# S5 core on 64 columns of the array with the imaginary state unsummed, and sparse attention's pairs begun at the first turned heads

## The edit

In the S5 core the sum for the imaginary state is no longer formed: PE multiplies the two addends by the same matrix and sums them in PSUM. The drive's matmuls are split into two of 64 stationary columns each, and the turn of the output uses all 128 rows with 64 columns. In sparse attention the scores of pairs 0 and 1 come right behind the turns of the first two head groups. The compressed scores and their softmax move between later pairs, the fillers behind the first two pairs' scores and before the compressed scores (16 matmuls) are gone, the pair values of the first tile open their own bank, the gate is computed as 1 / (1 + exp(-x)), with the exponential on ACT and the rest on DVE, and weight conversions and PSUM copies are spread in another way. ACT copies the first job of every other pair in the first tile, and in the second tile the first jobs of all but pairs 10 and 13.

```diff
--- before.py
+++ after.py
@@ -850,9 +850,9 @@
             pe_chunk(pe, f"memv{l}", after={2 * f + 2: lambda f=f: pe_mix_lift(pe, l, [f]) for f in range(KT // 2)})
             pe_heads(pe, f"memk{l}", lambda t, i: mk_nat[:, t, i * P:(i + 1) * P], MEM_H, P, [f"memk{l}.nat1"])
 
-        def pe_heads(pe, tag, src, n, width, ready, busy={}):
-
-            for a in range(n // 2):
+        def pe_heads(pe, tag, src, n, width, ready, busy={}, pairs=None):
+
+            for a in range(n // 2) if pairs is None else pairs:
                 if a in busy:
                     b = take(pe, "T", f"{tag}.hb{a}")
                     pe_busy(pe, b, busy[a])
@@ -2063,8 +2063,6 @@
                     nc.gpsimd.tensor_tensor(o[:, :, :, 1:NC4], z, w, ALU.mult).then_inc(*done("s5_pool", f"s5.p{q}.{i}"))
                 pool.wait_ge(*when(f"s5.p{q}.0"))
                 pool.wait_ge(*when(f"s5.p{q}.1"))
-                nc.gpsimd.tensor_tensor(c[:, 1, :, 1:NC4], c[:, 1, :, 1:NC4], s[:, 0, :, 1:NC4], ALU.add
-                                        ).then_inc(*done("s5_pool", f"s5.xi{q}"))
                 nc.gpsimd.tensor_tensor(c[:, 0, :, 1:NC4], c[:, 0, :, 1:NC4], s[:, 1, :, 1:NC4], ALU.subtract
                                         ).then_inc(*done("s5_pool", f"s5.x{q}"))
             pool.wait_ge(*when(f"s5.x{KT - 1}"))
@@ -2081,8 +2079,6 @@
                 nc.vector.tensor_tensor(o[:, :, :, 1:NC4], z, w, ALU.mult).then_inc(*done("s5_dve", f"s5.p{q}.{i}"))
             dve.wait_ge(*when(f"s5.p{q}.0"))
             dve.wait_ge(*when(f"s5.p{q}.1"))
-            nc.vector.tensor_tensor(c[:, 1, :, 1:NC4], c[:, 1, :, 1:NC4], s[:, 0, :, 1:NC4], ALU.add
-                                    ).then_inc(*done("s5_dve", f"s5.xi{q}"))
             nc.vector.tensor_tensor(c[:, 0, :, 1:NC4], c[:, 0, :, 1:NC4], s[:, 1, :, 1:NC4], ALU.subtract
                                     ).then_inc(*done("s5_dve", f"s5.x{q}"))
 
@@ -2307,8 +2303,10 @@
                 pe.wait_ge(*when(f"s5.us{q}"))
                 for i in range(2):
                     for j in range(4):
-                        last = nc.tensor.matmul(psum[:, b, i * 256 + j * NC4:i * 256 + (j + 1) * NC4], s5_E[:, 4 * q + j, i, :], u4[q][j],
-                                                start=True, stop=True)
+                        for x in range(2):
+                            half = slice(STATE * x, STATE * x + STATE)
+                            last = nc.tensor.matmul(psum[half, b, i * 256 + j * NC4:i * 256 + (j + 1) * NC4],
+                                                    s5_E[:, 4 * q + j, i, half], u4[q][j], start=True, stop=True)
                 last.then_inc(*done("s5_pe", f"s5.bu{q}"))
 
             def y_turn(q):
@@ -2317,8 +2315,8 @@
                 for r in range(L4):
                     for x in range(2):
                         half = slice(NC4 * x, NC4 * x + NC4)
-                        last = nc.tensor.matmul(psum[half, b, r * NC4:(r + 1) * NC4], y_chunk[q][half, r * NC4:(r + 1) * NC4],
-                                                ident[half, half], start=True, stop=True)
+                        last = nc.tensor.matmul(psum[half, b, r * NC4:(r + 1) * NC4], y_chunk[q][:, r * NC4:(r + 1) * NC4],
+                                                ident[:, half], start=True, stop=True)
                 last.then_inc(*done("s5_pe", f"s5.yt{q}"))
 
             for q in range(2):
@@ -2335,7 +2333,8 @@
                 if q == 0:
                     ahead = take(pe, "A", "s5.yb1")
                     pe_busy(pe, ahead, 4)
-                for label, x, i in ((f"s5.xi{q}", by_cos[q % 2][:, 1], 1), (f"s5.x{q}", by_cos[q % 2][:, 0], 0)):
+                for label, x, i in ((f"s5.p{q}.0", by_cos[q % 2][:, 1], 1), (f"s5.p{q}.1", by_sin[q][:, 0], 1),
+                                    (f"s5.x{q}", by_cos[q % 2][:, 0], 0)):
                     pe.wait_ge(*when(label))
                     for j in BY_HALF:
                         last = nc.tensor.matmul(y[j // 2][:, :, j % 2, :], x[:, j, :], s5_D[:, 4 * q + j, i, :],
@@ -2853,12 +2852,15 @@
             return pair_t[j % 4][:, 0:2 * pair_keys(j // 2) // P, :]
 
         def copied_by_act(j):
-            return j % 2 == 0
+            p = j // 2
+            return j % 2 == 0 and (p % 2 == 0 if PAIRS[p][0] == 0 else p not in (10, 13))
 
         def pe_pair_scores(pe, p):
             (t, a), nk = PAIRS[p], pair_keys(p)
             for i in range(2):
                 take(pe, "S", f"nsa.sm.s{p}.{i}")
+            if t == 0 and a % 2 == 0:
+                pe.wait_ge(*when(f"nsa.qT{a // 2}"))
             for i in range(2):
                 r = slice(HD * i, HD * i + HD)
                 last = nc.tensor.matmul(psum[:, pools["S"][i], 0:2 * nk].rearrange("p (b k) -> p b k", b=2),
@@ -2885,7 +2887,7 @@
                         last = nc.tensor.matmul(
                             psum[HD * i:HD * i + HD, o_banks[t][a // 4], (a % 4) * P:(a % 4 + 1) * P],
                             vn[:, kb, j % 2, HD * (a // 2):HD * (a // 2) + HD], job_turned(j)[:, i * nb + kb, :],
-                            start=False, stop=True, skip_group_check=True)
+                            start=(t == 0 and a % 4 == 0 and j % 2 == 0 and kb == 0), stop=True, skip_group_check=True)
             last.then_inc(*done("softmax_pe", f"nsa.sm.pv{p}"))
 
         def dve_pair_max(dve, p):
@@ -2940,11 +2942,11 @@
 
         PAIRS_AHEAD = 2
 
-        def pe_pairs(pe, o_banks, between, waiting):
+        def pe_pairs(pe, o_banks, between, first):
             n, m = len(PAIRS), PAIRS_AHEAD
             for p in range(m):
                 pe_pair_scores(pe, p)
-                waiting[p]()
+                first[p]()
             for p in range(n):
                 if p + m < n:
                     pe_pair_scores(pe, p + m)
@@ -2957,8 +2959,6 @@
 
         def act_pairs(act, between):
             n, m = len(PAIRS), PAIRS_AHEAD
-            for p in range(m):
-                act_pair_exp(act, p)
             for p in range(n):
                 if p + m < n:
                     act_pair_exp(act, p + m)
@@ -2970,17 +2970,15 @@
 
         def dve_pairs(dve, between):
             n, m = len(PAIRS), PAIRS_AHEAD
-            for p in range(m):
-                dve_pair_max(dve, p)
             for j in range(2 * m - 1):
                 dve_pair_sum(dve, j)
             for p in range(n):
                 if p in between:
                     between[p]()
+                if p + m < n:
+                    dve_pair_max(dve, p + m)
                 if p + 1 < n:
                     dve_pair_sum(dve, 2 * p + 3)
-                if p + m < n:
-                    dve_pair_max(dve, p + m)
                 for j in (2 * p, 2 * p + 1):
                     if not copied_by_act(j):
                         pair_copy(dve, "dve", j)
@@ -2997,12 +2995,13 @@
             pe_chunk(pe, "qg.0", lifted="qx", after={2: lambda: pe_lift(pe, "qx", nat(h), KT, h_ready("ff2"), pairs=[2, 3])})
             pe_chunk(pe, "qg.1")
             pe_chunk(pe, "qg.2")
-            pe_heads(pe, "nsa.q", lambda t, i: q_nat2[:, t, i * P:(i + 1) * P], NH // 2, P,
-                     lambda a: [f"nsa.qn{a}"], busy={3: 3})
-
-            for t in range(T):
-                b = take(pe, "T", f"cmp.scores{t}")
-                pe_busy(pe, b, 2)
+            heads = lambda pairs, busy={}: pe_heads(pe, "nsa.q", lambda t, i: q_nat2[:, t, i * P:(i + 1) * P], NH // 2, P,
+                                                    lambda a: [f"nsa.qn{a}"], busy=busy, pairs=pairs)
+            heads([0, 1])
+            o_banks = [[take(pe, "A", f"nsa.o0{x}") for x in range(2)], [0, 1]]
+
+            def compressed_scores(t):
+                b = o_banks[1][t] = take(pe, "A", f"cmp.scores{t}")
                 if t == 0:
                     pe.wait_ge(*when("nsa.qT3"))
                     pe.wait_ge(*when("cmp.kT1"))
@@ -3011,11 +3010,12 @@
                     last = nc.tensor.matmul(o[:, :, 0:n_blocks(t)], qT[:, a, t * P:(t + 1) * P],
                                             kcTz[:, :, NCMP * (a // 2):NCMP * (a // 2) + n_blocks(t)], start=True, stop=True)
                 last.then_inc(*done("cmp_pe", f"cmp.s{t}"))
-            o_banks = [[take(pe, "A", f"nsa.o{t}{x}") for x in range(2)] for t in range(T)]
+
             def compressed_turn():
                 for t in range(T):
                     pe.wait_ge(*when(f"cmp.p{t}"))
-                    b = take(pe, "T", f"cmp.ptb{t}")
+                    b = o_banks[1][t]
+                    free_bank(pe, b, f"cmp.ptb{t}")
                     for x in range(2):
                         last = nc.tensor.transpose(psum[:, b, x * P:(x + 1) * P],
                                                    xc[:, t, 8 * x:8 * x + 8, :].rearrange("p h c -> p (h c)"), ident[:])
@@ -3025,14 +3025,16 @@
                 pe.wait_ge(*when("cmp.pT1"))
                 pe.wait_ge(*when("cmp.vc1"))
 
+                for x in range(2):
```

(74 more changed lines are left out.)

## What the kernel has to compute

```python
def _s5_mixer(u, ...):                       # 64 groups of 16 channels, state of 64
    ...
    bu_re = jnp.einsum('bsgh,gph->bsgp', ug, bb_re)
    bu_im = jnp.einsum('bsgh,gph->bsgp', ug, bb_im)
    ...
    _, _, x_re, x_im = lax.associative_scan(combine, (la_re, la_im, bu_re, bu_im), axis=1)
    y = (jnp.einsum('bsgp,ghp->bsgh', x_re, c_re) - jnp.einsum('bsgp,ghp->bsgh', x_im, c_im)
         + d_skip * ug)
    y = jax.nn.gelu(y.reshape(bsz, seq, D_MODEL))
    return y * jax.nn.sigmoid(y @ w_glu)

def _nsa_mixer(u, kv, w_qg, q_norm, w_o, rel_bias):
    qg = u @ w_qg
    q = _rmsnorm(qg[..., :N_HEADS * HEAD_DIM].reshape(...), q_norm)
    gates = jax.nn.sigmoid(qg[..., N_HEADS * HEAD_DIM:].reshape(...))
    o_cmp, p_slc = _compressed_branch(q, k_cmp, v_cmp, rel_bias)
    ...
    o_slc = _selected_branch(q, k_slc, v_slc, idx, rel_bias)
    o_win = _window_branch(q, k_win, v_win, rel_bias)
    o = gates[..., 0:1] * o_cmp + gates[..., 1:2] * o_slc + gates[..., 2:3] * o_win
    return o.reshape(bsz, seq, D_MODEL) @ w_o
```

## Where the time went without the edit

| | |
|---|---|
| median of 3 runs | 1417.92 us (1417.42 to 1420.69) |
| the profiled execution | 1416.95 us, span 1415.2 us |
| busy PE / DVE / ACT / POOL | 97% / 59% / 57% / 24% |
| granted TensorE clock, mean | 0.996 |
| S5 core | about 620 to 661.6 us of the span |
| sparse attention, head turns to output projection | 1137.5 to 1202.5 us of the span |

### Profiler output for the unedited kernel

How to read it: one execution, slowest core, us unless ns; L and a number is a source line. 1 busy time by engine, 2 the same in 40 slices (tenths; PEclk the granted TensorE clock), 3 DMA queues, 4 the chain that set the end, 5 groups by cost and what they waited for, 6 DMA issues and landing times.

```text
span 1415.2 us, 22091 instructions
## 1 busy us (share of the span) xinstructions
PE 1373.9 (97%) x7351; PEld 1140.7 (81%) x7351; DVE 830.8 (59%) x1334; ACT 801.4 (57%) x1325; POOL 345.4 (24%) x405
## 2 busy tenths in 40 slices
PE   7999999999999999989999999999999988999998
PEld 6888878898787888878788888888888865888887
DVE  6547765456667566557755555645555666565553
ACT  7768466585775454454744445765444557554442
POOL 2011000013259999968200000010000026000000
PEclk9999999999999999999999999999999999999999
DMA  9641635531467555224965664586656410475561
GB/s 337 191 130 46 223 120 160 175 112 58 168 149 223 179 164 155 84 60 130 270 206 182 192 189 147 185 170 217 185 187 190 127 60 17 134 223 183 188 193 45
DMA packets 170864, 224.75 MB, mean 159 GB/s; under 512 B 14865, under 2 KB 114273, under 8 KB 170785
## 3 DMA queue, kind: packets, MB, share of 16 engines
q1 hardware_dynamic: 167888, 217.18, 48.7%
q0 software_dynamic: 2320, 6.18, 2.5%
q10 hardware_dynamic: 576, 0.35, 0.1%
HBM read 221.16 MB, written 1.44 MB: 157 GB/s over the span
## 4 chain that ended last, share of the span: by engine, by line
PE 48%; DVE 3%; POOL 2%; ACT 2%; issue 1%; ACTq 0%; POOLq 0%; DVEq 0%
PE psum L1638 12%; PE psum L1626 8%; PE psum L1628 8%; PE psum L1627 8%; PE psum L392 2%; PE psum L394 2%; PE psum L393 2%; PE psum L1665 1%; ACT w_hi L332 1%; POOL arena L2063 1%; PE psum L2685 1%; PE psum L2864 1%; PE psum L2875 1%; DVE w_lo L340 1%; PE psum L418 1%
## 5 line engine op out<-in xcount | busy, mean ns | idle before, releaser
L1844 DVE TENSOR_TENSOR w_lo<-w_raw,w_hi 128x1024 fp32r<-128x1024 f32 x216 | 281.4, 1306 | 272.9 <-ACT w_hi L1764 272.6
L1764 ACT ACTIVATE w_hi<-w_raw 128x1024 fp32r<-128x1024 f32 x216 | 228.7, 1060 | 306.6 <-PE psum L1628 217.1
L340 DVE TENSOR_TENSOR w_lo<-w_raw,w_hi 128x1024 fp32r<-128x1024 f32 (+5 forms) x191 | 228.6, 1223 | 115.9 <-ACT w_hi L332 114.6
L1626 PE MATMUL psum<-w_hi,x_hi 128*128 128x512 f32 x704 | 280.2, 398 | 1.3 <-ACT arena L2771 0.5
L1628 PE MATMUL psum<-w_hi,x_lo 128*128 128x512 f32 x704 | 274.9, 390 | 0.0
L1627 PE MATMUL psum<-w_lo,x_hi 128*128 128x512 f32 x704 | 274.2, 389 | 0.0
L332 ACT ACTIVATE w_hi<-w_raw 128x1024 fp32r<-128x1024 f32 (+5 forms) x191 | 192.8, 1038 | 98.4 <-PE psum L394 56.7
L392 PE MATMUL psum<-w_hi,x_hi 128*128 128x512 f32 (+6 forms) x608 | 230.2, 379 | 1.2 <-DVE w_lo L340 0.6
L394 PE MATMUL psum<-w_hi,x_lo 128*128 128x512 f32 (+6 forms) x608 | 225.5, 371 | 0.0
L393 PE MATMUL psum<-w_lo,x_hi 128*128 128x512 f32 (+6 forms) x608 | 225.1, 370 | 0.0
L1626 PEld LDWEIGHTS psum<-w_hi,x_hi 128*128 128x128 f32 x704 | 132.3, 188 | 28.5 <-issue 1.5
(11 more groups left out here) (435 smaller groups left out, 1737.9 us busy)
## 6 DMA issues: line engine op xcount, KB each, us to landing
w_raw<-in_ffn_w_in SPq DMA_DIRECT2D x352, 256.0 KB, 3.2
w_raw<-in_ffn_w_out SPq DMA_DIRECT2D x176, 256.0 KB, 2.8
w_raw<-in_w_in SPq DMA_DIRECT2D x88, 256.0 KB, 3.6
w_raw<-in_w_out SPq DMA_DIRECT2D x32, 256.0 KB, 3.9
w_raw<-in_w_kv SPq DMA_DIRECT2D x24, 256.0 KB, 2.9
w_raw<-in_mem_wk SPq DMA_DIRECT2D x16, 256.0 KB, 5.2
w_raw<-in_mem_wv SPq DMA_DIRECT2D x16, 256.0 KB, 5.1
w_raw<-in_mem_wq SPq DMA_DIRECT2D x16, 256.0 KB, 6.4
```

Source lines behind the costliest of these rows:

```text
L340: nc.vector.tensor_tensor(w_lo[:, s, 0:size(u)], w_raw[:, s, 0:size(u)], w_hi[:, s, 0:size(u)].bitcast(F32), ALU.subtract).then_inc(lo_rea ...
L1626: nc.tensor.matmul(o, xh, whi, start=(kt == 0), stop=False)
L1764: nc.scalar.activation(w_hi[:, s, :], w_raw[:, s, :], ACT.Copy).then_inc(hi_ready, 1)
L1844: nc.vector.tensor_tensor(w_lo[:, s, :], w_raw[:, s, :], w_hi[:, s, :].bitcast(F32), ALU.subtract).then_inc(lo_ready, 1)
```

## Forecast, written ahead of the run

The prediction took POOL, PE and DVE, each near 4.16 us per slice, to bound the S5 core and PE to bound sparse attention. Savings of 0.5 and 6.5 us, about 7 us together, gave 1411.0 us, range 1404 to 1419.

## On the chip

Faster: a run takes 0.69% less time than it did.

The changed kernel takes 1407.94 us, the median of 3 runs (1407.54 to 1408.01), against 1417.92 us before. The ratio is 0.9931, 95% interval 0.9911 to 0.9952: faster by 7 to 13 us.

What follows compares the result with a forecast made beforehand.

Steps and rivals of the forecast that it cites:

- 0.5 us less in the S5 core: S5 core: PE and DVE keep their periods, so only the last slice's sum is saved, within 2 us either way.
- 6.5 us less in sparse attention: Sparse attention: first turn 10.5 us earlier, less 3.6 us of moved compressed scores and 0.5 us of new waits.
- PE's period, its time per slice of 128 channels, would stay near 4.2 us: S5 core: a shorter drive on PE, 1.4 to 1.6 us, against about 0.55 us more output matmuls per slice.
- another form's 43 ns per record: S5 drive on PE: cost per instruction from the nearest form, 64 columns with 64 moving, 5.5/128, for 32 instructions.
- the prediction's case for a slower kernel: S5 core: at 69 ns per 64-column instruction, drive 2.2 us, turn 1.1 us, time 1424 us; chance of slower 0.11.
- DVE's period would stay there too: S5 core: DVE's scans, like PE's work, keep a period near 4.2 us per slice.
- only the last slice's sum, about 0.5 us, comes back: S5 core: of the imaginary sums taken off POOL, 0.72 us per slice, only the last one shortens the time.
- the first pair's probabilities are turned 10 to 11 us earlier: Sparse attention on PE: the first pair's turn moves from 1154.12 to near 1143.5.
- The first exponential, forecast some 6 us earlier: Sparse attention: with the first turned heads there before 1137.5, the first exponentials can begin some 6 us earlier.
- 3.6 us of compressed scores move between the pairs and cost 0.5 us of new waits: Sparse attention: compressed scores and softmax are moved, not removed; 3.6 us and 0.5 us are subtracted from the 10.5 us.
- the second tile's pairs keep their pace: Sparse attention: the second tile's pairs already fill PE, so their pace does not change.

## Review

### Why the range of the prediction held although its terms did not

The forecast was 1411 us, 7 us less, made of 0.5 us less in the S5 core and 6.5 us less in sparse attention. The kernel became 10 us faster by the medians (1417.92 to 1407.94 us), 9.2 us in the traced spans, made of 5.75 us ahead of sparse attention and 3.4 us within it. The direction and the range held; both terms were mis-sized, one too small and one too large, and the errors cancelled in part. That part of the hit is luck.

**The main cause: two engines were full at once in the S5 core, and the change relieved both.** Before, in 20 us of the core PE was busy 19.48 us and POOL 19.28 us. Taking POOL's sum away alone left the time as it was (ratio 0.9997, 0.9988 to 1.0007), and PE was then busy 20.00 of 20 us. The 64 columns alone gave 1.7 us (ratio 0.9988, 0.9979 to 0.9998). Both together, with sparse attention as before, gave 5.2 us by the medians (1412.25 against 1417.45 us; by the ratio 2.4 to 5.7 us). By these times alone the surplus over 1.7 and 0.3 us is not far from the noise; the traces show it clearly. POOL's work in the core, first product to last difference, took 29.96 us before, 27.89 us without the sum, 29.80 us with the columns and 24.35 us with both, and sparse attention began 0.35, 1.14 and 6.93 us earlier, in this order. So most of what each part is worth shows only with the other in place. The trace with both parts is of the fastest of seven runs, 1.8 us below their median; in the changed kernel sparse attention began 5.75 us earlier.

**The forecast that PE's period, its time per slice of 128 channels, would stay near 4.2 us: wrong.** It set the drive, PE's matmuls for the state inputs, at 1.4 to 1.6 us from another form's 43 ns per record, and added 0.55 us of output matmuls. The drive measured 1.10 us for 32 records, 34 ns each, down from 2.00 us for 16. The turn of the output took 0.63 us after 0.68 us, where the prediction's case for a slower kernel had 1.1 us. The period fell from 4.16 to 3.50 us, with the output matmuls in it. The Trainium skill, "TensorEngine Tiling (Array Packing)", section "Key Properties", says that different tiles can load weights and multiply in parallel; the trace agrees, since weight loads of 138 ns and matmuls of 223 ns, 32 of each, lie within 1.10 us. Before, 16 loads of 192 ns and 16 matmuls of 275 ns lay within 2.00 us, so there was overlap then too, but less.

**The forecast that DVE's period would stay there too: wrong.** Before, DVE waited 0.54 us for the drive in a slice, a sign that it had room. Over the stretch it was busy 17.80 of 20 us, so about 3.7 us of each 4.16 us slice. And part of that was no work: the scaling of a later slice's input took 1.22 or 1.23 us in two of its four runs inside the core and 0.53 and 0.59 us in the others. In the changed kernel it takes 0.52 to 0.55 us in three of four, and with the S5 part alone in all four, 0.53 to 0.57 us; DVE then runs at 17.96 of 18 us, at the shorter period. With the columns alone it took 1.22 or 1.23 us in three of four, and DVE was busy 20.00 of 20 us, so there the third engine was full as well.

**The forecast that only the last slice's sum, about 0.5 us, comes back: wrong.** From its first product to its last difference POOL takes 25.53 us instead of 29.96 us. With the shorter drives ahead of the loop the last difference ends 6.85 us earlier (649.56 against 656.40 us), of which 5.75 us arrive at sparse attention. The rest is probably lost at the gate weights: they are loaded into buffers that the core uses to its end, and a load of 4.55 us is on the chain of waits now. Another 1.2 us were lost inside the core: the first of the four scalings on DVE took 1.53 us in the changed kernel's trace, POOL waited 1.33 us for DVE behind it, and POOL's stretch was 25.53 us long; with the S5 part alone that scaling took 0.53 us and the stretch 24.35 us.

**The forecast that the first pair's probabilities are turned 10 to 11 us earlier: right.** From the heads' turns to the first pair's turn it was 21.00 us and is 10.12 us. The first exponential, forecast some 6 us earlier, begins 7.7 us earlier, counted from the heads' turns. It is not the removal of the fillers that did this. With them alone removed the kernel was as slow as before (ratio 1.0003, 0.9993 to 1.0013), and the first turn came 20.50 us behind the heads' turns. The new order is what remains, together with the new form of the gate: before, ACT loads a function table twice in this stretch, 1.28 us each at 1138.89 and 1140.69, and after only once, at 1130.28. No run changed the gate alone, so its share is not shown.

**The forecast that 3.6 us of compressed scores move between the pairs and cost 0.5 us of new waits: the move right, the waits too small.** From the first pair's turn to the output projection takes 7.4 us more. Of this, 3.6 us are the compressed scores, as forecast, and 0.7 us the turns of the compressed softmax, which were not counted. PE's waits in that stretch rose from 5.1 to 9.6 us, 4.5 us where 0.5 us were forecast; this is the term that was mis-sized. The remaining 1.4 us came back; PE ran parts of the stretch before at a lower clock (0.55 from 1155 to 1158 us), and the compressed branch's values took 3.81 us after against 4.54 us. That the second tile's pairs keep their pace came out nearly so: 3.9 of the 4.5 us of waits lie ahead of 1163 us, in the first tile's pairs and the compressed branch. There PE and DVE wait for each other: the maxima on DVE wait for the scores on PE (6.5 us in all), and the scores wait for DVE (3.6 us behind the first pair's turn, 3.0 of them ahead of 1163 us, and 2.4 us ahead of that turn). PE was busy 16.85 and DVE 18.14 of the 20.50 us from 1137.5 to 1158 us. Fillers of 8.2 us added on PE made the stage 4.6 us longer, so PE's waits could take 3.6 us in. Sixteen more reductions on DVE (5.9 us) made it 6.9 us longer, but PE's clock was at 0.50 to 0.72 for much of that, so this does not give DVE's room. Two reasons are likely, the single pair of score banks, which PE and DVE use in turn, and the conversions and compressed softmax that stand ahead of the maxima on DVE; neither was tried apart.

### What to carry to other kernels

Where two engines are both at over 96% of a loop, price a change for the pair of them: relieving one gave 0.3 or 1.7 us here and relieving both 5.2 us, so a measurement of one part alone would have thrown the change away. Before calling an engine full, take its busy time over a stretch of many periods, not the sum of its rows. Idle time of an engine is room only if nothing else waits for its next instruction: put a small amount of work there and see how much of it comes out at the end. Read from the trace how long the added work took and at what clock PE ran: fillers meant as 3.8 us took 8.2 us, and reductions on DVE came with a slower PE.

### What the runs showed of the hardware

Narrow weight loads overlap far better than I had assumed. With weights of 128 x 128 and 64 moving columns the drive took 2.00/16 = 125 ns per record, and with weights of 128 x 64 and the same moving columns 34 ns, so the same product split in two takes 55% of the time. The Trainium skill, "TensorE: Matmul & The Clock Gate", section "The mechanism", says that weight loads overlap with running matmuls only when the row group differs. Here both halves use all 128 rows and the loads (138 ns each by the records, 32 of them) still fit in 1.10 us, so the measurement decides against that for column halves.

DVE is slowed beside POOL, as far as the rows show it; no run changed this alone. DVE's scaling, a product of two operands in SBUF (128 x 256, f32), takes 0.42 to 0.59 us in most of its runs in the S5 core and 1.22 or 1.23 us in others, once each 0.79 and 1.53 us. The long ones start early in a POOL product of 1.26 us and end just behind its change to the next (DVE 638.30 to 639.53 us, POOL's change at 639.19); a short one starts shortly before that change (DVE 636.68 to 637.23 us, POOL's change at 636.91). The Trainium skill, "GPSIMD Engine Reference", section "Key points", says that POOL shares its SBUF interfaces with VectorE and that DVE instructions with two SBUF inputs contend with it; the trace agrees. DVE's products that read one operand from PSUM kept their time (0.66 to 0.69 us for 128 x 512) with and without the sum and the columns.

Waits on PE can cost a second time when the clock falls behind them. With the reductions added on DVE (stretch, length, busy PE, PEld, DVE, ACT, POOL, then granted clock):

```profile
1138.00:1142.00 4.00, 2.90 (x24) 1.67 (x22) 3.96 (x26) 3.57 (x17) 3.13 (x8) 1.00 0.00 0
1142.00:1146.00 4.00, 2.69 (x25) 1.95 (x24) 3.96 (x16) 1.92 (x9) 2.90 (x4) 1.00 0.42 131
1146.00:1150.00 4.00, 4.00 (x25) 3.34 (x26) 3.38 (x18) 1.65 (x8) 2.84 (x7) 0.57 0.42 131
1150.00:1154.00 4.00, 4.00 (x20) 3.35 (x19) 1.78 (x12) 1.86 (x9) 0.87 (x3) 0.50 0.01 2
```

PE was busy 2.90 and 2.69 of 4 us, and then the granted clock stood at 0.50, the 1.2 GHz level. The second compressed scores took 3.62 us there:

```profile
1150.69 3.62 PE L3016 MATMUL psum<-arena 128*128 128x30 f32 x16
```

In the changed kernel, at full clock, they take 1.97 us. So part of the 6.9 us by which 5.9 us of reductions lengthened the stage is the clock. The Trainium skill, "TensorE: Matmul & The Clock Gate", section "What's actually happening", describes the half rate as the default that activity lifts, with levels of 1.2 and 2.4 GHz; both levels appear here. With fillers added on PE instead, the clock stayed at 1.00 from 1139 us on. In the changed kernel it stayed at 1.00 too, although PE was busy only 2.42 and 2.98 us in the 4 us stretches from 1154 and 1158 us, so these rows do not say which waits bring the fall.
